# Attention's values held as two stationary halves, a reordered first stage, and decay differences on ScalarE

## The diff under test

- **Attention.** Values are kept as `hi` beside `lo`: 128 columns that PE holds stationary. Probabilities are split as well: every turned bank is copied by ACT as `hi` (float32r) and DVE subtracts to get `lo`. Two units of one head (256 queries, a group) share one values product: per block of keys two float32r products of 256 columns. The result stands with the values' two halves above each other; ACT copies it out, and one product for each unit with a constant `twice` (two identity matrices above each other, made in setup) adds the halves and turns them. DVE divides by the row sums of both units in one instruction. Units run head by head; MLA's groups in the order 0, 3, 1, 2. Output tiles have 256 columns, three buffers.
- **Parts of attention.** The values of memory, of GQA and of MLA are split after they are made: two copies on ACT and two subtractions on DVE in the cross parts and at row tiles 3 and 4 of GQA, two subtractions on DVE per row tile in MLA's rows. MLA's operands are split head by head into two buffers, all `lo` on POOL.
- **Front.** SP loads rows of `x` ahead of the filter network's tensors. DVE scales and splits all eight row tiles ahead of the first layer; the second layer runs after four steps of the schedule, which interleaves 16 steps instead of 12 before it begins building. All eight key and value blocks have the 256-column form; values are turned by PE afterwards (`vt` steps). DVE makes `lo` for these eight blocks.
- **State space.** ACT forms the differences as `Relu` with scale -1 and the row's sum as bias, eight instructions, and then the exponential with scale -1.

The diff, cut to its core:

```diff
     first = [("hy", f, half, part) for f in range(20) for half in range(2) for part in range(2)]
-    first += [("turn", 8), ("turn", 9)] + [("kv", b) for b in range(8)]
+    first += [("turn", 8), ("turn", 9), ("kv", 0)]
+    for n in range(4):
+        first += [("kv", n + 1), ("vt", n)]
+    first += [("kv", n) for n in (5, 6, 7)]
...
+    def lo(self, e, i):
+        if i < len(self.srcs):
+            o = self.block(i)
+            e.wait_ge(*self.w_hi.at(i + 1))
+            e.tensor_tensor(o.lo, self.raw_of(i), o.hi.bitcast(F32), ALU.subtract
+                            ).then_inc(*(self.w_lo if i < self.turn else self.w_lo_v).inc())
...
     def sync(e):
         column = lambda ap: ap.rearrange("(p a) -> p a", a=1)
+        load_x(e, 0)
+        e.dma_start(grow[:], row_bc(g, D)).then_inc(*g_in.dma())
...
             e.dma_start(t, src, allow_slow_non_contiguous=True).then_inc(*c_in.dma())
-        load_x(e, 0)
...
         W.load(e, 0)
+        load_x(e, 3)
         W.load(e, 1)
+        for t in range(4, 8):
+            load_x(e, t)
         load_w3(e, 0)
-        for t in range(3, 8):
-            load_x(e, t)
...
     def vector(e):
         e.memset(ones[:], 1.0).then_inc(*init.inc())
+        for t in range(8):
+            scale(e, t)
+            if t:
+                turn_lo(e, t - 1)
+        turn_lo(e, 7)
         layer_v(e, 0)
-        for t in range(3):
-            scale(e, t)
-        turn_lo(e, 0)
-        layer_v(e, 1)
-        for t in range(3, 8):
...
+        layer_v(e, 1)
         for s in schedule:
             if s[0] == "hy" and s[2:] == (1, 1):
                 hy_v(e, s[1])
+                if s[1] == 1:
+                    h_split_lo(e)
+                if s[1] == 19:
+                    W.lo(e, 20)
...
+        self.qgs = [0, 1, 2, 3] if mask is None else [0, 3, 1, 2]
+        self.units = [(h, qg, qt) for h in range(heads) for qg in self.qgs for qt in range(2)]
...
+        self.y = P.ring("y", 3, [128, 256])
...
-                e.wait_ge(*self.copied(i - 2))
+                e.wait_ge(*self.lo.at(i - 1))
...
+    def turn_hi(self, e, u):
+        g = u // 2
+        if u % 2 == 0 and g >= self.npt:
+            e.wait_ge(*self.v.at(g - self.npt + 1))
         for i, j0, nj in self.banks(u):
-            if i % 2 == parity:
-                e.wait_ge(*self.t.at(i + 1))
...
-                dst = self.pt[u % self.npt][:, j0:j0 + nj, :]
-                src = self.P.ps[:, 4 + parity, 0:nj * 128].rearrange("p (k n) -> p k n", k=nj)
-                if parity:
-                    e.tensor_copy(dst, src).then_inc(*self.odd.inc())
-                else:
-                    e.activation(dst, src, ACT.Copy).then_inc(*self.even.inc())
-
...
+    def turn_lo(self, e, u):
         for i, j0, nj in self.banks(u):
-            e.wait_ge(*self.copied(i))
-        if u % 2 == 0 and u >= 4:
-            e.wait_ge(*self.y_done.at(u // 2 - 1))
+            pt, ps = self.turned(u, i, j0, nj)
+            e.wait_ge(*self.hi.at(i + 1))
+            e.tensor_tensor(pt.lo, ps, pt.hi.bitcast(F32), ALU.subtract).then_inc(*self.lo.inc())
+
+    def values_mm(self, e, g):
+        h, qg, _ = self.units[2 * g]
+        pt, o, nkb = self.pt[g % self.npt], self.P.ps[:, 6, :], self.blocks(g)
+        e.wait_ge(*self.lo.at(self.first[2 * g + 2]))
+        if g:
...
         for j in range(nkb):
-            m = e.matmul(o, self.pt[u % self.npt][:, j, :], self.value(h, j), start=j == 0, stop=j == nkb - 1)
+            c0 = 0 if self.mask is None else max(0, j - qg * 2) * 128
+            e.matmul(o[:, c0:256], self.value(h, j), pt.hi[:, j, c0:256], start=j == 0, stop=False)
+            m = e.matmul(o[:, c0:256], self.value(h, j), pt.lo[:, j, c0:256], start=False, stop=j == nkb - 1)
         m.then_inc(*self.v.inc())
...
+    def parts_a(self, e, g):
+        e.wait_ge(*self.v.at(g + 1))
+        if g >= 2:
+            e.wait_ge(*self.folded.at(g - 1))
+        e.activation(self.ot[g % 2][:], self.P.ps[:, 6, 0:256], ACT.Copy).then_inc(*self.ot_in.inc())
...
+    def fold_mm(self, e, g):
...
+        e.wait_ge(*self.ot_in.at(g + 1))
...
         for a in range(2):
-            m = e.tensor_scalar(self.o[p % 2][:, a * 64:a * 64 + 64], self.result_ap(p, a, 64),
-                                self.st[(2 * p + a) % 8][:, 3:4], None, ALU.mult)
...
+            m = e.matmul(self.P.ps[:, 7, a * 64:a * 64 + 64], self.ot[g % 2][:, a * 128:a * 128 + 128], self.twice,
+                         start=True, stop=True)
+        m.then_inc(*self.folded.inc())
...
+    def divide_v(self, e, g):
...
+        e.wait_ge(*self.folded.at(g + 1))
...
+        e.tensor_tensor(self.o[h // 2 % 2][:, 2 * qg:2 * qg + 2, h % 2 * 64:h % 2 * 64 + 64],
+                        self.P.ps[:, 7, 0:128].rearrange("p (a d) -> p a d", a=2), bc(self.st[g % 5][:, 2, :], [128, 2, 64]),
+                        ALU.mult).then_inc(*self.o_done.inc())
...
+    def result_mm(self, e, g):
...
+            e.wait_ge(*self.o_done.at(g + 1))
+            for a in range(2):
+                m = e.transpose(self.P.ps[:, 7, 256 + a * 128:384 + a * 128], self.o[h // 2 % 2][:, 2 * qg + a, :], self.P.ident[:])
+            m.then_inc(*self.o_t.inc())
...
-            if u >= 6 and u % 2 == 0 and u - 6 < self.N:
-                self.result_mm(e, (u - 6) // 2)
-            if 0 <= u - 4 < self.N:
-                self.values_mm(e, u - 4)
-
-    def vector(self, e, before_pair=None):
+            if 5 <= u < self.N + 5 and u % 2:
+                self.values_mm(e, (u - 5) // 2)
+            if 6 <= u < self.N + 6 and u % 2 == 0:
+                self.fold_mm(e, (u - 6) // 2)
+            if 7 <= u < self.N + 7 and u % 2:
...
+        if t in (3, 4):
+            half = slice(4 * t - 12, 4 * t - 8)
+            e.wait_ge(*v_hi.at(t - 2))
+            e.tensor_tensor(vS[:, half, :, 64:128], v5[:, half], vS[:, half, :, 0:64].bitcast(F32), ALU.subtract
+                            ).then_inc(*v_lo.inc())
...
+        for hf in range(2):
+            kn, v, v4 = kv(t, hf)
+            e.wait_ge(*v_hi.at(2 * t + hf + 1))
+            e.tensor_tensor(v4[:, :, 64:128], v, v4[:, :, 0:64].bitcast(F32), ALU.subtract).then_inc(*v_lo.inc())
         e.wait_ge(*q_ev.at(2 * t + 2))
...
+    def operands_hi(e, h):
+        if h < 8:
+            for src, o in ((kT, ks), (qT, qs)):
+                if h >= 2:
+                    e.wait_ge(*at.s.at(8 * (h - 1)))
+                e.activation(o[h % 2].hi, src[:, h, :], ACT.Copy).then_inc(*op_hi.inc())
+
...
+    def gpsimd(e):
+        for h in range(8):
             for i, (src, o) in enumerate(((kT, ks), (qT, qs))):
                 e.wait_ge(*op_hi.at(2 * h + i + 1))
-                e.tensor_tensor(o[h % 4].lo, src[:, h, :], o[h % 4].hi.bitcast(F32), ALU.subtract).then_inc(*done.inc())
...
-    def exponents_v(e, n):
-        c, g = n // 4, n % 4
-        if g == 0:
-            e.wait_ge(*r_in[c % 2].landed(c // 2 + 1))
-        if n >= 3:
-            e.wait_ge(*y_mm.at(n - 2))
-        for h in range(8):
-            k = e.tensor_scalar(dec[n % 3][:, h, :], rr[c % 2][:, g * 8 + h, :], cs[:, c, g * 8 + h:g * 8 + h + 1], 0.0,
-                                ALU.subtract, ALU.min)
-        k.then_inc(*ex_v.inc())
...
     def exponents_a(e, n):
-        e.wait_ge(*ex_v.at(n + 1))
-        e.activation(dec[n % 3][:], dec[n % 3][:], ACT.Exp).then_inc(*ex_a.inc())
+        c, g = n // 4, n % 4
+        if g == 0:
+            e.wait_ge(*r_in[c % 2].landed(c // 2 + 1))
+        if n >= 3:
+            e.wait_ge(*y_mm.at(n - 2))
+        for h in range(8):
+            k = e.activation(dec[n % 3][:, h, :], rr[c % 2][:, g * 8 + h, :], ACT.Relu, scale=-1.0,
+                             bias=cs[:, c, g * 8 + h:g * 8 + h + 1])
+        k.then_inc(*ex_r.inc())
+        e.wait_ge(*ex_r.now())
+        e.activation(dec[n % 3][:], dec[n % 3][:], ACT.Exp, scale=-1.0).then_inc(*ex_a.inc())
```

More of the change, by code:

```diff
@@ L200, in vector @@
         e.memset(K.eps[:, 1:2], 1e-5)
+        e.wait_ge(*got.landed(1))
+        e.tensor_tensor(K.twice, K.ident[:, 0:64], K.ident[:, 64:128], ALU.add)
     def idle(e):
@@ L1398, in keys_a @@
         e.activation(self.mS.hi, self.mk[:], ACT.Copy).then_inc(*self.m_hi.inc())
+        e.wait_ge(*self.mv_in.landed(1))
+        for j in range(2):
+            e.activation(self.vS[:, j, :, 0:64], self.v4(j), ACT.Copy).then_inc(*self.mv_hi.inc())
     def keys_v(self, e):
@@ L2702, in operands_lo @@
-    def operands_lo(e, p, done):
-        for h in (2 * p, 2 * p + 1):
+    at = Attn(P, 8, lambda h: T, terms, lambda h, j: vS[:, j, h, :], lambda k: at.place(yD[512:1024, :], k),
+              lambda e, h: e.wait_ge(*op_lo.at(2 * h + 2)), K.twice, mask=mask[:], gate=lambda k: at.place(gD, k))
+    def operands_hi(e, h):
[4 more added lines that the diff above has]
+                e.activation(o[h % 2].hi, src[:, h, :], ACT.Copy).then_inc(*op_hi.inc())
```

421 lines of the change are left out of this document (225 added, 196 removed).

## The computation

```python
# cross attention, grouped-query attention (12 query heads, 4 key heads, 1024 keys of width 64)
s = jnp.einsum('bqhgd,bkhd->bhgqk', qblk, k).astype(jnp.float32) * scale
p = jax.nn.softmax(s, axis=-1).astype(v.dtype)
return jnp.einsum('bhgqk,bkhd->bqhgd', p, v)
# latent attention (MLA): 8 heads, causal, the result times silu(gate)
outs.append(jnp.einsum('bhqk,bkhd->bqhd', p, v[:, :kend]))
# memory keys and values, 256 rows, for both cross attentions
mk, mv = jnp.split(mem_n @ w_kv, 2, axis=-1)
# state space: chunks of 128 rows, 32 heads in 4 groups
seg = cs_h[..., :, None] - cs_h[..., None, :]
decay = jnp.where(causal, jnp.exp(jnp.where(causal, seg, 0.0)), 0.0)
y_diag = jnp.einsum('bcghls,bcsghp->bclghp', cb[:, :, :, None] * decay, xf)
```

## Baseline

| | |
|---|---|
| runs, median (lowest to highest) | 4805.73 us (4792.28 to 4809.95), 3 runs |
| the profiled execution | 4804.61 us, of which the span from first to last instruction is 4802.8 |
| mean granted TensorE clock | 0.885 of full |
| busy: PE, PEld, DVE, ACT, POOL | 80%, 69%, 57%, 37%, 19% |
| instructions | 52,739 |

### Profiler output for the unedited kernel

One profiled execution on the slowest core, in us unless ns is written; L12 is line 12 of the kernel. 1 busy time (PEld: TensorE's weight loads), 2 busy tenths in 40 slices (PEclk: granted clock), 3 DMA queues, 4 the chain that ended last, 5 costly groups with the idle time before them and its releaser, 6 DMA issues. The chain is left out here.

```text
span 4802.8 us, 52739 instructions
## 1 busy us (share of the span) xinstructions
PE 3828.5 (80%) x20726; PEld 3316.4 (69%) x20726; DVE 2751.7 (57%) x3777; ACT 1781.5 (37%) x2391; POOL 905.1 (19%) x587
## 2 busy tenths in 40 slices
PE   6998676667999685999759986887985999756677
PEld 5787565556888584998648885675975988634466
DVE  5454399437777418566267776524544035578844
ACT  4122111325667303555137665424433222222222
POOL 2333222011111001000111110120102322234311
PEclk8998788788999796999879998897797999877789
DMA  4232312446999422000459998220034222243351
GB/s 135 95 110 92 137 66 70 143 162 239 350 346 349 154 73 50 10 10 19 170 186 352 352 346 279 70 78 14 19 127 118 92 86 88 66 144 104 107 197 40
DMA packets 358750, 677.59 MB, mean 141 GB/s; under 512 B 57767, under 2 KB 205479, under 8 KB 353384
## 3 DMA queue, kind: packets, MB, share of 16 engines
q1 hardware_dynamic: 329176, 565.41, 34.2%
q0 software_dynamic: 29328, 108.81, 6.8%
HBM read 551.59 MB, written 122.55 MB: 140 GB/s over the span
## 5 line engine op out<-in xcount | busy, mean ns | idle before, releaser
L1652 DVE TENSOR_TENSOR w_lo<-w_raw,w_hi 128x1536 fp32r<-128x1536 f32 (+1 forms) x344 | 643.3, 1905 | 204.3 <-ACT w_hi L1646 203.8
L1646 ACT ACTIVATE w_hi<-w_raw 128x1536 fp32r<-128x1536 f32 (+1 forms) x352 | 563.9, 1606 | 276.3 <-DMA w_raw<-in_exp_w_up 112.3
L185 PE MATMUL ps<-uT_hi,w_hi 128*128 128x512 f32 (+1 forms) x976 | 392.0, 402 | 20.3 <-POOL w_lo L370 17.8
L186 PE MATMUL ps<-uT_lo,w_hi 128*128 128x512 f32 (+1 forms) x976 | 385.0, 394 | 0.0
L187 PE MATMUL ps<-uT_hi,w_lo 128*128 128x512 f32 (+1 forms) x976 | 384.7, 394 | 0.0
L185 PE MATMUL ps<-w_hi,xT_hi 128*128 128x384 f32 x1024 | 350.7, 342 | 24.8 <-DVE xT_lo L1784 14.0
L187 PE MATMUL ps<-w_hi,xT_lo 128*128 128x384 f32 x1024 | 343.7, 336 | 0.0
L186 PE MATMUL ps<-w_lo,xT_hi 128*128 128x384 f32 x1024 | 343.7, 336 | 0.0
L185 PE MATMUL ps<-w_hi,uT_hi 128*128 128x256 f32 (+1 forms) x1024 | 295.1, 288 | 33.1 <-POOL w_lo L370 26.4
L185 PE MATMUL ps<-w_hi,y_hi 128*128 128x512 f32 x640 | 253.2, 396 | 79.1 <-DVE w_lo L370 79.1
L187 PE MATMUL ps<-w_hi,uT_lo 128*128 128x256 f32 (+1 forms) x1024 | 294.9, 288 | 0.0
(11 more groups left out here) (460 smaller groups left out, 8964.3 us busy)
## 6 DMA issues: line engine op xcount, KB each, us to landing
w_raw<-in_exp_w_gate SPq DMA_DIRECT2D x128, 768.0 KB, 7.8
w_raw<-in_exp_w_up SPq DMA_DIRECT2D x128, 768.0 KB, 6.2
w_raw<-in_exp_w_down SPq DMA_DIRECT2D x96, 1024.0 KB, 12.4
w_raw<-in_ssd_w_in SPq DMA_DIRECT2D x21, 1024.0 KB, 5.5
rows<-csD SPq DMA_DIRECT2D x8, 2048.0 KB, 14.2
KD<-kst POOLq DMA_DIRECT2D x12, 1024.0 KB, 4.2
K<-KD SPq DMA_DIRECT2D x12, 1024.0 KB, 4.8
y_raw<-yD SPq DMA_DIRECT2D x24, 512.0 KB, 9.0
```

What stands on the lines that cost most here:

```text
L185: e.matmul(out, a.hi, b.hi, start=start, stop=False)
L186: e.matmul(out, a.hi, b.lo, start=False, stop=False)
L1646: e.activation(wsp[n % NSPLIT].hi[:, 0:w], raw[n % NRAW][:, 0:w], ACT.Copy).then_inc(*w_hi.inc())
L1652: e.tensor_tensor(o.lo[:, 0:w], raw[n % NRAW][:, 0:w], o.hi[:, 0:w].bitcast(F32), ALU.subtract).then_inc(*done.inc())
```

## Measured

New time over old: 0.972, so faster.

The changed kernel took 4665.47 us (median of 4 runs, 4659.51 to 4672.15) where the kernel before, measured beside it, took 4806.63: a ratio of 0.972, 95% interval 0.970 to 0.974. The forecast of 4692 lies 27 us above it, and the range of 4630 to 4780 holds it. In a second session the same kernel took 4665.70. The profiled execution took 4663.06 us, 141.6 less than that of before.

A forecast was written before the change was run, and what follows sets the result against it. It took PE to bound GQA and MLA's attention, DVE the state space, chains MLA's rows and the front's ends. Phase terms summed to -113 us from 4804.6, giving 4692 us, range 4630 to 4780.

The forecast's parts named there:

- GQA, full heads: GQA's 12 full heads: a pair of units falls from 7.29 to 6.18 us, DVE and ACT staying under; -53 us.
- GQA, the rest, and the cross phase: Row tiles' subtractions +2 us, GQA's cross heads at 2.5 us a pair +4, cross phase with extra splitting +6.
- the term +5: MLA's rows: two subtractions per tile that PE's next tile waits for, partly covered; +5 us (0 to 9).
- MLA's attention: MLA's attention: values -14 us, first head's `lo` on POOL +2, clock 8 us regained; -20 in all.
- Front: Front: earlier scaling of `x` at the start, -15 us (-3 to -18); 256-column values at the end, -18 (-5 to -28).
- stay behind: Front: the filter's spectrum, interleaved one step later, stays behind; no separate gain was counted for it.
- State space: State space: differences leave full DVE for ACT, 3.4 us for each of six chunks plus 8; -28 us (-10 to -48).
- The wait beside POOL: State space: wait within DVE's 4.81 us group beside a 3.61 us POOL instruction; passes to a DVE neighbour, 3.0 discounted.
- 1: Rival: DVE and ACT set attention's pace, a pair stays near 7.29 us; 4765 us, chance 0.17.
- 2: Rival: the differences cost ACT 0.6 us each, so the state space gains nothing; 4720 us, chance 0.09.
- 3: Rival: PE's new waits lower its clock, GQA partly at 1.2 GHz; 4840 us with half the pairs, chance 0.07.
- 4: Rival: fold and split cost what shorter values save, DMAs set the front's ends; within 24 us of before, chance 0.05.

The follow-up runs named there:

- fold_late: Changed kernel with folding product, division, result's turn and output copy each one unit later: 4681.02 us, 0.975 of the kernel before.
- lead12: Changed kernel with the front's second list starting after 12 steps, as before the change, instead of 16: 4674.70 us, 0.973 of the kernel before.
- kv_pool: Changed kernel with `lo` of the eight key and value weight blocks made by POOL again instead of DVE: 4670.22 us, 0.973 of the kernel before.
- xb_three: Changed kernel with the fold a pair later, plus three state-space input buffers, fetched a chunk earlier: 4639.28 us, 0.966 of the kernel before.

## Looking back

### Why the prediction was right, and where its terms were not

- **GQA, full heads: right by its own steps.** -53 forecast, -52.3 measured (1849.25 to 2140.65 for 343.7 us before); pair 6.15 for 6.18; ACT and DVE covered. The margin of 0.6 us a pair was taken from busy times; `fold_late` shows a thinner one, about 0.1 us, where one bank's two readings follow each other.
- **GQA, the rest, and the cross phase.** Row tiles +2.4 (+2 forecast), GQA's cross heads +7.0 (+4), cross phase +7.4 (+6). The pair of cross heads went to 2.4 to 2.8 us, 2.56 on average, for 2.5, and PE's waits at the fold (L1382) come to 7.1 us there: the chain through the fold's bank was probably priced a little low.
- **MLA's rows: the term +5 was not seen**, -0.7. The subtractions are there, 0.76 us for two, and PE's wait for the DVE step that comes behind them (L2679) grew from 37.2 to 40.6, but the clock rose from 0.77 to 0.84.
- **MLA's attention: the step that failed in two sizes.** Forecast -14 values, +2 start, -8 clock. The first score came 2.3 us later (6.05 us into the phase for 3.71), as said, but that was made up within 14 us. PE's busy time fell by 33, so with the values' 14 the clock gave some 19, not 8, and about half the regained clock was the new order of the query groups, of which the step did not speak. Against it stand 21 us more idle time; the fold's waits, which the step had not counted for this phase at all, are 23 us. The two misses nearly cancel, which is luck: -12 in this profile, -15 in the middle one of seven, for -20.
- **Front: the step that failed is the middle, put at nothing.** The start gave 11.9 us by the third eviction (-15 forecast). The end, from the first key product on, gave 18.9 (96.1 us before, 77.2 now; -18 forecast). Between the two lie 16.4 more (365.2 to 348.8), where the forecast let the spectrum "stay behind". With `lead12` the middle is 365.5 again and the end 69.4: four steps of lead took 17 us from the middle and gave 8 back at the end. In the middle PE's waits for DVE's `SD` fell from 14.3 us, before and with `lead12`, to 9.8, and its clock rose from 0.97 to 1.00. `lo` on DVE gave 2 to 8 us by `kv_pool`, less than its eight times 1.1. The start and the 256-column values were not undone one by one.
- **State space: right mechanism, small by a third.** -28 forecast, -41 measured. Each of six chunks gave 4.3 us (3.4), the first 11.4 and the last 4.0 (8 for both). The first chunk stood fully bare: its differences and what waited for them lay ahead of everything. The wait beside POOL passed to a neighbour, as was said. Part of the gain was lost again in a longer wait for the next chunk's input (28.3 to 42.8 us), on which the step had nothing; `xb_three` got 17 us of phase from it.
- **The rivals.** 1 and 2 were excluded by the change's own trace (pair 6.15; Relu 0.30); 3 by GQA's clock, 1.00 with gaps in the cross heads too; 4 by the time itself. In the sum the front (-14 more than forecast), the state space (-13) and MLA's rows (-6) outweigh MLA's attention (+8) and GQA (+4); with the -5 of phases that did not change, that is most of the 27 us by which the time came out lower.

### What to carry to other kernels

Price a moved instruction by the engine that is full in that stage, not by its own duration on either engine: eight differences that cost ACT half as much again took 41 us off the phase. When a full engine is relieved, look for the transfer whose wait it used to cover and start that earlier in the same edit. And where a list alternates between two steps, the place of a short product matters more than its cost: moved by one unit it lost 16 us in GQA, by two it won 9 in MLA.

### What was not expected of the hardware

The order of unlike units alone moved TensorE's granted clock: the same 1056 products had 0.93 of full speed with short and long units alternating and 0.87 in ascending order, with idle time of 41 and 44 us. And what the forecast had said of DVE's wait beside POOL could be seen: it does not vanish with the instruction that showed it. The operation with two SBUF operands that came next took 3.13 us for its 0.69, while a neighbour that reads PSUM did not change.
